# Fetching eight row blocks for the combine step during the last expert steps

### What is the reference?

```python
def moe(h, w_router, b_corr, w_g, w_u, w_d, ws_g, ws_u, ws_d):
    idx, wts = route(h, w_router, b_corr)      # 8 picks of each token
    ...
    def expert_block(args):
        tok, wt, e = args
        xb = h[tok]
        hid = jax.nn.silu(xb @ w_g[e]) * (xb @ w_u[e])
        return (hid @ w_d[e]) * wt[:, None].astype(h.dtype)
    ...
    routed = jnp.zeros_like(h).at[buf_tok].add(yb.reshape(-1, d))
    shared = (jax.nn.silu(h @ ws_g) * (h @ ws_u)) @ ws_d
    return shared + routed
```

### Which lines change?

Eight of the row blocks (the first two tiles, four picks each) are fetched before `all_stored`. The picks are taken in reverse order, so that these are the four that lie earliest in the order of steps. For them SyncE waits until the stores have passed the latest step that holds any of the rows, a number that routing works out with a few more VectorE operations and one small matmul. The buffers, and the shared down weights, move to the ring places of the last four steady experts, in the order in which `FREED` says they come free.

```diff
+EARLY_AT = P
...
+                over_at = total[REST:REST + 1, 1:2]
+                link(nc.vector.tensor_scalar(over_at, total_i[REST:REST + 1, 1:2], float(STEADY[layer] // 2), 2.0, ALU.is_gt, ALU.mult))
+                link(nc.vector.tensor_tensor(over_at, over_at, total_i[REST:REST + 1, 1:2], ALU.mult))
+                nc.vector.tensor_scalar(rest_row[:, OVER_AT:OVER_AT + 1], over_at, 1.0, None, ALU.max)
...
+                link(nc.vector.reduce_max(latest[:, 0:2], at_block[:, 0:2, TOPK - 4:TOPK], AX))
+                nc.vector.reduce_max(latest[:, 2:3], latest[:, 0:2], AX).then_inc(latest_set, 1)
...
+                pe.wait_ge(latest_set, 1)
+                nc.tensor.matmul(rows[0:1, P:2 * P], latest[:, 2:3], tr.ident[:], start=True, stop=True).then_inc(latest_turned, 1)
...
+                dve.wait_ge(latest_turned, 1)
+                link(nc.vector.reduce_max(newest[:], rows[0:1, P:2 * P], AX))
+                link(nc.vector.tensor_scalar(halves[:, 0:1], newest[:], 2.0, None, ALU.add))
+                link(nc.vector.tensor_scalar(halves[:, 1:2], newest[:], 1.0, 2.0, ALU.add, ALU.max))
+                link(nc.vector.tensor_scalar(halves[:], halves[:], 1, 4, ALU.logical_shift_right, ALU.logical_shift_left))
+                nc.vector.tensor_copy(tr.blocks[0:1, EARLY_AT:EARLY_AT + 2], halves[:])
...
+    AHEAD = 8
...
-        room = ring[:, 2:5, :].rearrange("p s n -> p (s n)").rearrange("p (i n) -> p i n", n=D)
-        got = [room[:, i, :] for i in range(BUFS)]
+        freed_first = [homes[(STEADY[layer] + i) % S1] for i in range(S1)]
+        room = [ring[:, x, :].rearrange("p (i n) -> p i n", n=D) for x in freed_first]
+        GOT_FROM = [0, 4, 10]
+        got = [room[0][:, 2 + i, :] for i in range(4)] + [room[1][:, i, :] for i in range(6)] + [room[2][:, i, :] for i in range(2)]
...
-                sp.wait_ge(y_done, entry(REST, FILLER_END_AT + filler_places[-1], 1, MOST[layer]))
-                for x in range(S2):
-                    fillers = len(range(x, NE - STEADY[layer], S2))
-                    sp.wait_ge(gu_landed[S1 + x], 32 * fillers + 32)
-                    sp.wait_ge(down_landed[S1 + x], 16 * fillers + 16)
-                sp.dma_start(ring[:, 0, 0:2 * D], dr["w_sh_down"][layer].rearrange("(p k) n -> p (k n)", k=2)) \
+                y = tr.rows_y.rearrange("(t p k) n -> t p k n", p=P, k=TOPK)
+                over = entry(REST, OVER_AT, 1, MOST[layer])
+                early = [table(sp, EARLY_AT + q, 16, 8 * MOST[layer], 0) for q in range(2)]
+                freed = [entry(FREED, STEADY[layer] - S1 + i, 1, MOST[layer]) for i in range(3)]
+                sp.wait_ge(y_done, over)
+                sp.wait_ge(y_done, freed[0])
+                sp.dma_start(room[0][:, 0:2, :].rearrange("p i n -> p (i n)"), dr["w_sh_down"][layer].rearrange("(p k) n -> p (k n)", k=2)) \
                     .then_inc(shared_landed, 16)
-                y = tr.rows_y.rearrange("(t p k) n -> t p k n", p=P, k=TOPK)
-                sp.wait_ge(all_stored, 2)
+                for q in range(2):
+                    sp.wait_ge(stored[q], early[q])
                 for j, (n, k) in enumerate(seq):
+                    if j in GOT_FROM[1:]:
+                        sp.wait_ge(y_done, freed[GOT_FROM.index(j)])
+                    if j == AHEAD:
+                        sp.wait_ge(all_stored, 2)
                     old = j - BUFS
                     if old in by_pe:
                         sp.wait_ge(taken, by_pe.index(old) + 1)
                     if old in by_dve:
                         sp.wait_ge(added, by_dve.index(old) + 1)
-                    sp.dma_start(got[j % BUFS], y[tiles[n], :, k, :]).then_inc(fetched[j % BUFS], 16)
+                    sp.dma_start(got[j % BUFS], y[tiles[n], :, TOPK - 1 - k, :]).then_inc(fetched[j % BUFS], 16)
```

More of the change, by code:

```diff
@@ L1377 @@
 FILLER_AT, FILLER_END_AT = 0, NE
-PAIRS_AT, LAST_AT, LAST_BUT_ONE_AT, STORED_AT, STEADY_AT = (2 * NE + i for i in range(5))
+PAIRS_AT, LAST_AT, LAST_BUT_ONE_AT, STORED_AT, STEADY_AT, OVER_AT = (2 * NE + i for i in range(6))
+EARLY_AT = P
 def tile_major(cat):
@@ L1439, in route @@
         cols = ph.sb("cols", [P, 3])
+        latest, newest, halves = ph.sb("latest", [P, 3]), ph.sb("newest", [1, 1]), ph.sb("halves", [1, 2], I32)
         total = ph.sb("total", [REST + 1, 2])
@@ L1459, in route @@
         tab = ph.ps("tab", [P, QUADS, MAXBLK])
-        rows = ph.ps("rows", [3, P])
+        rows = ph.ps("rows", [3, 2 * P])
         by_place = ph.ps("by_place", [P, 3, NE])
@@ L1469, in route @@
         tokens_done, repeated = ph.sem("tokens"), ph.sem("repeated")
+        latest_set, latest_turned = ph.sem("latest_set"), ph.sem("latest_turned")
         cols_set, rows_done, rows_set = ph.sem("cols_set"), ph.sem("rows_done"), ph.sem("rows_set")
@@ L1543, in _ @@
                 pe.wait_ge(cols_set, 1)
-                nc.tensor.matmul(rows[:], cols[:], tr.ident[:], start=True, stop=True).then_inc(rows_done, 1)
+                nc.tensor.matmul(rows[:, 0:P], cols[:], tr.ident[:], start=True, stop=True).then_inc(rows_done, 1)
                 at = shared_part(at, here * KD - (n_t - 1) - at)
+                pe.wait_ge(latest_set, 1)
+                nc.tensor.matmul(rows[0:1, P:2 * P], latest[:, 2:3], tr.ident[:], start=True, stop=True).then_inc(latest_turned, 1)
                 for n in range(n_t):
@@ L1727, in _ @@
                     nc.vector.tensor_scalar(rest_row[:, at:at + 1], total_i[REST:REST + 1, 1:2], m, a, ALU.mult, ALU.add)
+                over_at = total[REST:REST + 1, 1:2]
+                link(nc.vector.tensor_scalar(over_at, total_i[REST:REST + 1, 1:2], float(STEADY[layer] // 2), 2.0, ALU.is_gt, ALU.mult))
+                link(nc.vector.tensor_tensor(over_at, over_at, total_i[REST:REST + 1, 1:2], ALU.mult))
+                nc.vector.tensor_scalar(rest_row[:, OVER_AT:OVER_AT + 1], over_at, 1.0, None, ALU.max)
                 dve.wait_ge(rows_done, 1)
-                link(nc.vector.tensor_copy(tr.blocks[0:3, 0:P], rows[:]))
+                link(nc.vector.tensor_copy(tr.blocks[0:3, 0:P], rows[:, 0:P]))
                 nc.vector.tensor_copy(token[0:1, :], rows[0:1, 0:P]).then_inc(rows_set, 1)
@@ L1811, in experts @@
     by_dve = [j for j, (n, k) in enumerate(seq) if k not in for_pe[n]]
-    by_pe = [j for j, (n, k) in enumerate(seq) if k in for_pe[n]]
+    by_pe = [seq.index((n + i, k)) for n in range(0, n_t, 2) for k in for_pe[n] for i in range(2)]
     weighed_at = {nk: x for x, nk in enumerate((n, k) for n in range(n_t) for k in for_pe[n])}
@@ L1839, in experts @@
         y_copied, y_seen = ph.sem("y_index_copied"), ph.sem("y_seen")
-        room = ring[:, 2:5, :].rearrange("p s n -> p (s n)").rearrange("p (i n) -> p i n", n=D)
-        got = [room[:, i, :] for i in range(BUFS)]
-        fs, sq, h_sq = [room[:, BUFS + i, :] for i in range(2)], room[:, BUFS + 2, :], room[:, BUFS + 3, :]
-        post = room[:, BUFS + 4:BUFS + 6, :]
+        freed_first = [homes[(STEADY[layer] + i) % S1] for i in range(S1)]
+        room = [ring[:, x, :].rearrange("p (i n) -> p i n", n=D) for x in freed_first]
+        GOT_FROM = [0, 4, 10]
+        got = [room[0][:, 2 + i, :] for i in range(4)] + [room[1][:, i, :] for i in range(6)] + [room[2][:, i, :] for i in range(2)]
+        fs, sq, h_sq = [room[2][:, 2 + i, :] for i in range(2)], room[2][:, 4, :], room[2][:, 5, :]
+        post = room[3][:, 0:2, :]
         f = [xT[0][:].rearrange("p k n -> p (k n)"), xT[1][:].rearrange("p k n -> p (k n)"), xg[0][:], xg[1][:]]
@@ L1849, in experts @@
         s_gu = [y4[:, 2, :], y4[:, 3, :], y4[:, 1, :]]
-        weigh = ring[:, 1, 0:len(weighed_at) * P].rearrange("p (x m) -> p x m", m=P)
+        weigh = ring[:, freed_first[3], 2 * D:2 * D + len(weighed_at) * P].rearrange("p (x m) -> p x m", m=P)
         post_loaded, fetched = ph.sem("post_loaded"), [ph.sem(f"fetched{i}") for i in range(BUFS)]
@@ L1857, in experts, with table @@
         s_y_placed, shared_added = ph.sem("s_y_placed"), ph.sem("shared_added")
-        def table(eng, at, low, high):
-            return eng.value_load(tr.blocks[REST:REST + 1, at:at + 1], min_val=low, max_val=high)
+        def table(eng, at, low, high, row=REST):
+            return eng.value_load(tr.blocks[row:row + 1, at:at + 1], min_val=low, max_val=high)
         def pair_count(eng):
@@ L2108, in _ @@
                                     down(1, o * UNROLLED + (u + 1), (u + 1) % S1, o * (UNROLLED // S1) + (u + 1) // S1, then)
-                wd = ring[:, 0, 0:2 * D].rearrange("p (k n) -> p k n", k=2)
+                wd = room[0][:, 0:2, :].rearrange("p i n -> p (i n)").rearrange("p (k n) -> p k n", k=2)
                 def shared_down(n):
@@ L2176, in _ @@
                 for (n, k), x in weighed_at.items():
-                    w = nc.scalar.activation(weigh[:, x, :], tr.ident[:], ACT.Copy, scale=tr.w8[:, n, k:k + 1])
```

(5 more changed lines are left out.)

### What does the profiler show before the change?

One profiled execution on the slowest core, in us unless ns is written; L12 is line 12 of the kernel. 1 busy time (PEld: TensorE's weight loads), 2 busy tenths in 40 slices (PEclk: granted clock), 3 DMA queues, 4 the chain that ended last, 5 costly groups with the idle time before them and its releaser, 6 DMA issues. The chain is left out here.

```text
span 2554.7 us, 41819 instructions
## 1 busy us (share of the span) xinstructions
PE 2312.3 (91%) x14794; PEld 965.3 (38%) x14795; DVE 1081.3 (42%) x2299; ACT 441.3 (17%) x994; POOL 722.9 (28%) x869
## 2 busy tenths in 40 slices
PE   6989888697899999999998799899679999999996
PEld 3554344553523333333323444454333333323222
DVE  3999364724643333323325412332363333232225
ACT  3222154422000000000012311432100000000011
POOL 0111101311255444545530000000134454544430
PEclk9999877898999999999999899999899999999998
DMA  8667000223289999999979410011447999999978
GB/s 303 213 219 264 20 1 1 78 74 141 94 351 412 409 389 411 387 392 387 372 281 381 143 43 0 1 66 38 176 161 305 411 412 412 411 396 397 373 305 314
DMA packets 153125, 634.99 MB, mean 249 GB/s; under 512 B 41628, under 2 KB 49416, under 8 KB 102720
## 3 DMA queue, kind: packets, MB, share of 16 engines
q1 hardware_dynamic: 98752, 496.17, 48.8%
q0 software_dynamic: 48656, 127.52, 13.7%
q10 hardware_dynamic: 5616, 10.04, 1.1%
HBM read 600.56 MB, written 65.13 MB: 261 GB/s over the span
## 5 line engine op out<-in xcount | busy, mean ns | idle before, releaser
L2047 PE MATMUL p_gu<-ring,p_xT 128*32 128x512 f32 (+1 forms) x7040 | 785.1, 598 | 18.8 <-DMA ring<-in_w_exp_up 12.0
L1973 POOL DMA_INDIRECT xg<-rows_x,p_idx x448 | 456.4, 1019 | 200.1 <-issue 106.4
L2047 PEld LDWEIGHTS p_gu<-ring,p_xT 128*32 128x32 f32 x7040 | 219.8, 110 | 499.9 <-issue 488.6
L2064 PE MATMUL p_y<-ring,p_hT 128*32 x3520 | 398.8, 592 | 2.7 <-DVE p_hT L2236 2.7
L2232 DVE TENSOR_TENSOR p_sg<-p_gu,p_sg 128x256 f32<-128x256 f32 x110 | 46.7, 425 | 618.8 <-ACT p_sg L2148 400.4
L2226 DVE STREAM_TRANSPOSE p_xT<-xg 128x1024 f32<-128x1024 f32 x112 | 232.2, 2073 | 12.9 <-DMA xg<-rows_x,p_idx 12.7
L2064 PEld LDWEIGHTS p_y<-ring,p_hT 128*32 128x32 f32 x3520 | 115.4, 110 | 265.0 <-issue 264.9
L2148 ACT ACTIVATE p_sg<-p_gu 128x256 f32<-128x256 f32 x110 | 42.3, 384 | 884.8 <-PE p_gu L2047 822.0
L2242 DVE COPY p_ys<-p_y 128x512 f32<-128x512 f32 x110 | 76.1, 692 | 212.4 <-PE p_y L2064 207.8
L1987 POOL DMA_INDIRECT rows_y<-p_ys,p_y_idx x110 | 113.2, 1029 | 97.0 <-POOL p_y_idx L1984 97.0
L1370 POOL TENSOR_TENSOR p_row<-p_tmp,p_mod_b 128x1024 f32<-128x1024 f32 x10 | 23.5, 2346 | 336.9 <-DVE p_tmp L1355 336.9
(11 more groups left out here) (457 smaller groups left out, 2424.3 us busy)
## 6 DMA issues: line engine op xcount, KB each, us to landing
ring<-in_w_exp_gate SPq DMA_DIRECT2D x128, 1024.0 KB
ring<-in_w_exp_up SPq DMA_DIRECT2D x128, 1024.0 KB
ring<-in_w_exp_down SPq DMA_DIRECT2D x128, 1024.0 KB
ring<-rows_y SPq DMA_DIRECT2D x80, 512.0 KB, 12.2
decays<-in_w_mod POOLq DMA_DIRECT2D x24, 1024.0 KB
cat_e<-in_w_mod POOLq DMA_DIRECT2D x16, 1024.0 KB
p_wmod<-in_w_mod SPq DMA_DIRECT2D x4, 2048.0 KB, 18.3
xg<-rows_x,p_idx POOLq DMA_INDIRECT x448
```

The lines of the kernel that those rows point to most:

```text
L1973: nc.gpsimd.indirect_dma_start(out=xg[q][:, part * D // QUADS:(part + 1) * D // QUADS], out_offset=None, in_=tr.rows_x[:, :].rearrange("t ...
L2047: mm = nc.tensor.matmul(gu[q][rows, :], xT[q][:, k, rows], (mine if j else other)[:, :, k, :], start=(k == 0), stop=(k == KD - 1))
L2064: mm = nc.tensor.matmul(yb[half][rows, :], hT[q][:, k, rows], (mine if j else other)[:, k, cols], start=(k == 0), stop=(k == 1))
```

### How long did it take before?

| what | value |
|---|---|
| time, median of 3 runs (lowest to highest) | 2557.14 us (2553.46 to 2562.84) |
| the profiled execution: its own time | 2556.51 us |
| its span in the trace | 2554.7 us |
| TensorE (PE) busy | 2312.3 us, 91% of the span |
| VectorE (DVE) busy | 1081.3 us, 42% |
| ScalarE (ACT), GpSimd (POOL) busy | 441.3 us, 722.9 us |
| fetches of `rows_y` (L1954, queue of SyncE) | 80, 512 KB each, median 12.2 us from issue to landing |

### Faster or slower?

About level: a run takes 0.46% less time than it did.

| | before | with the change |
|---|---|---|
| time, median of 20 runs each (lowest to highest) | 2556.05 us (2549.65 to 2573.66) | 2546.07 us (2541.10 to 2554.08) |
| ratio to before | 1 | 0.9954, 95% interval 0.9941 to 0.9966 |
| the profiled execution, time (span) | 2556.51 us (2554.7 us) | 2551.18 us (2549.4 us) |

The account below looks back on a forecast made before the run. The prediction took data movement to bound the kernel at the end of each layer's expert steps. 9 us per layer, 18 us for two, less 2.5 us of routing operations made 15.5 us, giving 2541 us, range 2534 to 2549.

Parts of the forecast that it names:

- the three cases: Whole kernel: chances of 0.76 for faster, 0.20 for no change within 0.5%, 0.04 for slower.
- Transfers set the end where the change acts: End of each layer's expert steps: kernel waits on data movement, transfer engines full at 411 GB/s after the last expert store.
- Eight blocks at 1.28 us, 10.2 us per layer: Layer ends: eight blocks of 524,288 bytes, 1.28 us each at 411 GB/s, move into the empty stretch, 10.2 us per layer.
- 9 us per layer are left of it: Layer ends: 9 us gained per layer after some losses, 18 us for two layers.
- a collision with the last stores: Layer ends: early fetches meet the last stores, one of three losses behind taking 9 us instead of 10.2 us per layer.
- the 12.8 us of transfers: Layer ends: eight blocks (10.2 us) plus shared down weights (1 MB, 2.6 us) are to be placed in the empty stretch.
- the 11.7 us to the stores' end: Layer 1's end: the expert product ending at 2482.33 leaves 11.7 us before the last store lands at 2493.99.
- The places come free a step or more before the end: Ring, end of expert steps: needed places come free a step or more early; a step earlier still gives ample room.
- The early picks are stored in time: End of expert steps: the earliest four picks of 256 tokens should be stored several steps before the end.
- VectorE has about as much work as the queue lasts: Layer ends: VectorE's work lasts about as long as the shortened queue, one of the losses behind taking 9 us per layer.
- 2.5 us for the routing operations: Each routing: some ten tiny VectorE operations, a small matmul and waits add about 1.2 us per layer, 2.5 in all.
- The way to the other side: Layer ends: a place held until the last step, or one late pick, blocks early fetching; routing cost stays, about 2560 us.

### Why was the prediction right in direction and too large in size?

The prediction was 2541 us with a range of 2534 to 2549 us; the kernel took 2546.07 us, 0.9954 of the time before (0.9941 to 0.9966). The range held it, but the gain was put at 16 us and is about 10. The likeliest of the three cases, faster by more than 0.5% at 76%, is not what the ratio says: it is 0.46%, with 0.5% inside its interval. Two errors of opposite sign stand in the sum, a gain at the layers' ends that was put too high and a cost of the new routing that was probably put too high, so part of the nearness is luck.

Two measures recur below. The "tail" of a layer is the time from VectorE's last copy of an expert result to its last addition to `h`; "stores complete" is when GpSimd goes on behind its wait for all stored rows, counted from that last copy. Two numbers are layer 0 and layer 1.

**The main cause.** Eight of the row blocks are fetched before the last expert rows are stored, and that is the whole gain: with all else of the change kept but no block fetched early the kernel took 2559.30 us, 1.0005 of the time before. The gain is smaller than the eight blocks' price (10.2 us per layer at 1.28 us each) because those fetches start about 5 us ahead of the copy of the last expert result and the last stores have to share the transfer engines with them: the stores were complete 11.7 us after the last expert result instead of 5.8 in layer 0, and 10.5 instead of 6.8 in layer 1, and the other blocks wait for that.

**Transfers set the end where the change acts: right.** With the change the transfers still run at 404 to 412 GB/s from 1360 us (layer 0) and from 2510 us (layer 1) on, until the last fetches, and the last fetch that the final chain waits for landed 5.9 us earlier against the last expert result in layer 1, as much as the tail became shorter. TensorE was close behind: that fetch waited for a buffer that TensorE freed, but the transfer engines were busy for a share of 0.94 to 1.02 between 2490 and 2520 us.

**Eight blocks at 1.28 us, 10.2 us per layer: right as a gross figure.** A kernel with four early blocks instead of eight had tails longer by 3.4 and 3.5 us; with the stores complete 1.5 and 1.8 us earlier there, the other four blocks come to 4.9 and 5.3 us, against 4 x 1.28 = 5.1 us.

**9 us per layer are left of it: this step failed.** The prediction named a collision with the last stores among the small losses, 1.2 us together. The tails shrank by 3.6 and 5.9 us against the kernel before. Measured against the kernel with no early block, the stores were complete 5.5 and 4.9 us later, and 10.2 less these gives 4.7 and 5.3 us; the tails shrank by 4.7 and 5.9 us against it. Fetching the eight blocks early and then once more, so that mainly the harm is left, lengthened the tails by 5.7 and 5.1 us and took 2568.34 us, 1.0054 of the time before; there the second fetch also waited some 3 us longer for the first, so the match is not exact evidence. The mechanism was named and its size was missed: the 12.8 us of transfers were held against the 11.7 us to the stores' end, and the stores themselves, which have to get through in that very stretch, were left out. Two stores of 512 KB are, as an estimate at the same 1.28 us each, 2.6 us more, 15.4 us in all; with the change it took 17.2 and 15.8 us from the start of the shared weights to the last store. The Trainium skill, "DMA: Bandwidth & Descriptors", section "Queues, rings and completion order", says that a DMA engine takes turns, packet by packet, between the queues that have work for it. The traces agree as far as they show it: a store issued behind many fetches was slowed, its wait growing from 2.94 to 8.82 us, and no run here shows the turns themselves.

**The places come free a step or more before the end: right, at the low end.** The place that the change waits for first came free one step before the end in both layers, though another came free a step earlier still. With the first two places exchanged, four blocks and the shared weights went out that step earlier (16.2 us ahead of the last expert result in layer 0 instead of 5.5), the stores were complete after 9.4 and 6.3 us, and the tails shrank by another 2.2 and 1.3 us; the timing of that kernel (0.9962, 0.9934 to 0.9989) doesn't resolve so little.

**The early picks are stored in time: right.** SyncE went from the shared weights to the first block in 0.46 us.

**VectorE has about as much work as the queue lasts: not the limit.** It waited for fetched rows for 23.1 us at the end of layer 0 (11.6 + 7.4 + 3.3 + 0.8) with the change. The shared weights were no limit either: moving layer 0's back out of the stretch shortened its tail by only 0.5 us.

**2.5 us for the routing operations: probably too dear.** From the cast in front of most of the new operations (three of 0.13 to 0.15 us stand ahead of it) to the first gather of the experts it took 27.2 us before and 27.5 us with them in layer 0, 20.9 and 20.3 us in layer 1. With the early fetches off, the new routing and everything else cost 0.05%, with an interval from -0.1% to 0.2%, so the timing alone does not rule out 2.5 us (0.1%).

**The way to the other side did not occur**: no place was held until the last step, and no late pick kept the fetches back.

### What carries over to other kernels?

When transfers are moved forward into an idle stretch, look first at what else must pass the same transfer engines in that stretch and is waited for: here two last stores of 512 KB, whose lateness took back about half of what the eight blocks saved (5.5 and 4.9 of 10.2 us). In this kernel that sum, the blocks moved times their price less the lateness of the stores that gate the rest, met the measured tails of four kernels and two layers within 0.6 us in seven of eight cases; in the eighth it was 2.3 us too high. More blocks and an earlier start both paid: four more blocks were worth 3.4 and 3.5 us of tail, a start one step earlier 2.2 and 1.3 us on top. The earlier start works by lateness: with four of the eight blocks issued a step earlier the stores were late by 3.2 and 0.7 us instead of 5.5 and 4.9.

### What did the runs show that was not expected?

Four early blocks delayed the last stores of layer 0 nearly as much as eight did (4.0 against 5.5 us), although the transfer engines' share had dropped to 0.28 and 0.39 in the 6 us around the completion of the stores. The sum of transfers does not explain it: the shared weights, four blocks and two stores are 10.2 us at 1.28 us for 512 KB, and the stores were complete 15.5 us after the weights' start. The windows read as if a store slowed by fetches ended with a thin remainder, so that the first blocks do most of the harm; why is open.

The first matmuls behind the last expert product came late and slow. TensorE in layer 0, in order of time, before and then with the change:

```profile
1339.74 7.11 PE L2124 MATMUL p_y<-ring,s_hT 128*128 128x512 f32 x16 [0.83 <-issue]
```

```profile
1343.02 9.74 PE L2150 MATMUL p_y<-ring,s_hT 128*128 128x512 f32 x16 [5.33 <-issue]
```

TensorE stood still for 5.33 us instead of 0.83 us although the shared weights had landed by then (4.9 us behind their start at 1332.23), and its row names nothing that it waited for. The trace's transfers point to the program's own code. The profile calls one kind of transfer "instruction". The last packet of 16 KB of that kind ahead of these matmuls ended 1.6 us before the first of them in both traces (at 1338.16 and 1341.40). The same distance, 1.6 to 1.7 us, stands at 13 of the 14 layer ends of the seven kernels; at the other, layer 1 of the kernel before, TensorE waited for the shared weights. Without early blocks the packet started before the last expert product ended (1337.18 against 1338.91 in layer 0 of the kernel before), with them after it (1340.36 against 1337.69 with the change). So the moved fetches probably delayed the code too; no run varied this alone, and it is not shown. Behind the pause the granted clock was 0.50, the lower level of 1.2 GHz, and the 16 matmuls took 9.74 us instead of 7.11 us. Blocks saved less lateness of the stores gives layer 0's tail within 0.1 us without the pause, so no cost of it shows there.
